# A gated three-branch trunk on eight cores: the second factor of the short convolution as seven products, own token ranges, other orders in three stages, the last six chunks by token halves

## What was changed

The inputs of branches A and B are computed on their own token ranges, less of the halo. The products `ab` move from plain chunks to `seven`, with their results in rows `ext(0)`, `ext(1)`. VectorE's order in branch A changes, with fewer taps; in branch C, ScalarE's order of `cz` and `cs` and the place of a weight sum. The embedding products of layer 0 come in token halves within the next gate chunk. Statistics and banks of `next_gates` change. In layer 1 chunks 10 to 15 of the embedding stage are computed first for tokens 0 to 511, then for 512 to 1023, and each half is normalised and stored by itself. The side buffers become three.

```diff
-    SEVEN += [("az", _l, j) for j in range(4)]
+    SEVEN += [(name, _l, j) for j in range(4) for name in ("ab", "az")]
...
+R_A = [Rng(27, 353, 3), Rng(60, 342, 3)]
+R_B = [Rng(15, 357, 3), Rng(45, 347, 3)]
+LAST = range(10, 16)
+ENDS = [(oc, t) for t in range(2) for oc in LAST]
...
+                take(3, 3)
+                take(2, 6)
                 proj(("ng", 0), ("g", l, 0), 0, acc, (act_out, "xg"), R, (dve_out, "ngo", 0))
-                for t in range(3):
-                    stat(t)
-                proj(("ng", 1), ("g", l, 0), 1, acc, None, R, (dve_out, "ngo", 1))
+                stat(0, 6)
+                stat(1, 7)
+                proj(("ng", 1), ("g", l, 0), 1, acc, None, R, (dve_out, "ngo", 1), {5: lambda: stat(2, 6)})
...
-                    two_chunks("ax", j, R_in, act_out)
-                    two_chunks("ac", j, R_in, dve_out)
-                    two_chunks("ab", j, R_out, dve_out)
+                    two_chunks("ax", j, R_A[l], act_out)
+                    two_chunks("ac", j, R_A[l], dve_out)
+                    gate_seven(("ab", l, j), l)
                     gate_seven(("az", l, j), l)
...
-                    two_chunks("bu", j, R_in, act_out)
+                    two_chunks("bu", j, R_B[l], act_out)
...
+                if not last:
+                    for oc in range(16):
+                        between = {8: lambda: pp_half(oc - 1, 0)} if oc else {}
+                        proj(("pg", l, oc), ..., between)
+                        if oc:
+                            pp_half(oc - 1, 1)
...
+                for i, (oc, t) in enumerate(ENDS):
+                    R_t.lo, R_t.nt = LO + t * 512, 1
+                    proj(("pg", l, oc, t), ...)
+                    ...
...
                 cs(0)
+                cs(1)
                 cz(3)
-                for u in range(1, 8):
-                    cs(u)
-                    if u + 3 < 8:
-                        cz(u + 3)
+                cs(2)
+                cs(3)
+                cz(4)
+                cs(4)
+                cz(5)
+                cs(5)
+                cz(6)
+                cs(6)
+                cz(7)
+                cs(7)
...
                     gated(0, us[0])
                     conv(1)
+                    wsums(("ab", l, j))
                     gated(1, us[1])
-                    conv(1)
+                    wsums(az)
+                    c22(("ab", l, j), ext(1))
+                    c12(("ab", l, j), ext(0))
                     ab(0, us[0])
-                    wsums(az)
                     conv(1)
                     ab(1, us[1])
                     if j == 3:
                         wsums(("mg", l, 0, 0, 0))
-                        conv(2)
+                        conv(1)
                     else:
-                        conv(6)
+                        conv(4)
...
                     branch_c(u - 1)
-                    if u == 6:
+                    if u == 5:
                         wsums(("mg", l, 2, 0, 0))
...
-            W.wait_ge(act_out, "fin_rs")
-            for k in range(16):
-                row = hrow(k)[:, 0:TOK]
-                ... ob, k
+                def end_out(t, ks):
+                    W.wait_ge(act_out, "fin_rs", t)
+                    for k in ks:
+                        row = hrow(k)[:, t * 512:t * 512 + 512]
+                        ... ob, k, t
+                for i, (oc, t) in enumerate(ENDS):
+                    ... pt, h2 on 512 tokens
+                    if i >= 9:
+                        end_out(0, (range(0, 5), range(5, 10), range(10, 16))[i - 9])
+                end_out(1, range(16))
```

More of the change, by code:

```diff
@@ L117, in build_pass @@
         ring = ec(nc.sbuf_tensor("ring", [128, 3, 4, 8, 128], BF16))
-        side = ec(nc.sbuf_tensor("side", [128, 2, 2, 256], BF16))
+        side = ec(nc.sbuf_tensor("side", [128, 3, 2, 256], BF16))
         par = ec(nc.sbuf_tensor("par_s", [128, NPAR], F32))
@@ L146, in build_pass @@
         ring_in = [count(f"ring_in{i}", 16) for i in range(3)]
-        side_in = [count(f"side_in{i}", 16) for i in range(2)]
+        side_in = [count(f"side_in{i}", 16) for i in range(3)]
         out_done = [count(f"out_done{i}", 16) for i in range(4)]
@@ L329, in weight, with proj @@
                 return ring[:, s, 2 * c + k // 8, k % 8, :]
-            def proj(group, block, c, src, src_ready, R, by):
+            def proj(group, block, c, src, src_ready, R, by, between={}):
                 b = bank_of[group] = take(R.nt)
@@ L335, in proj @@
                 for k in range(16):
+                    if k in between:
+                        between[k]()
                     lhsT = weight(block, k, c)
@@ L442, in next_gates, with stat @@
                 R = R_L[l][0]
-                def stat(t):
-                    b = bank_of["ns", t] = take(1)
+                def stat(t, b):
+                    bank_of["ns", t] = take(1, b)
                     claim(b, 1, (act_out, "nlog", t))
@@ L563, in pe_program, with pp, pp_half @@
                     gF = bank_of["fin",] = take(2)
-                    claim(gF, 2, (act_out, "fin_ln"))
+                    claim(gF, 2, (act_out, "fin_ln", 1))
                     busy.update((gF, gF + 1))
+                def pp(oc, lo, n, nt, *name):
+                    q = oc // 2
+                    s = place["pp", l, q]
+                    W.wait_ge(side_in[s], "pp", l, q)
+                    W.wait_ge(p_in, l)
+                    b = bank_of[name] = take(nt)
+                    claim(b, nt, (dve_out, "pt", *name[1:]))
+                    for k in range(2):
+                        for t in range(nt):
+                            mm = te.matmul(out=psa[:, b + t, 0:n], lhsT=side[:, s, k, (oc % 2) * 128:(oc % 2) * 128 + 128], rhs=pTs[:, k, lo + t * n:lo + t * n + n], start=(k == 0), stop=(k == 1))
+                    mm_done.then_inc(mm, *name)
+                    new_left_by["pp", l, q] = ("mm", *name)
+                if not last:
+                    def pp_half(oc, i):
+                        pp(oc, i * Th, Th // 2, 2, "pp", l, oc, i)
+                    for oc in range(16):
+                        between = {8: lambda: pp_half(oc - 1, 0)} if oc else {}
+                        proj(("pg", l, oc), ("pg", l, oc // 2), oc % 2, xn, (act_out, "xh", l), R_out, (act_out, "pg", l, oc), between)
+                        if oc:
+                            pp_half(oc - 1, 1)
+                    pp_half(15, 0)
+                    pp_half(15, 1)
+                    continue
                 def square_sum(kk):
@@ L573, in square_sum @@
                         sq = half(slot[:, 5, :], (kk // 2) % 2)
-                    for t in range(R_out.nt):
-                        lo = t * R_out.n
-                        mm = sum_parts(gF, t, ones[:, :], sq[:, lo:lo + R_out.n], kk == 0, kk == 15)
+                    for t in range(2):
+                        mm = sum_parts(gF, t, ones[:, :], sq[:, t * 512:t * 512 + 512], kk == 0, False)
                     mm_done.then_inc(mm, "osq", kk)
[L579 to L598, removed]
@@ L599, in pe_program, with end_sum @@
-            square_sum(14)
-            square_sum(15)
+                def end_sum(i):
+                    oc, t = ENDS[i]
+                    W.wait_ge(act_out, "osq", oc, t)
+                    mm_done.then_inc(sum_parts(gF, t, ones[:, :], end_sq(i), False, oc == 15), "osq", oc, t)
+                for oc in range(LAST[0]):
+                    proj(("pg", l, oc), ("pg", l, oc // 2), oc % 2, xn, (act_out, "xh", l), R_out, (act_out, "pg", l, oc))
+                    if oc:
+                        pp(oc - 1, 0, 512, 2, "pp", l, oc - 1)
+                    if oc >= 2:
+                        square_sum(oc - 2)
@@ new lines, in pe_program @@
+                for i, (oc, t) in enumerate(ENDS):
+                    R_t = Rng(LO, 512, 2)
+                    R_t.lo, R_t.nt = LO + t * 512, 1
+                    proj(("pg", l, oc, t), ("pg", l, oc // 2), oc % 2, xn, (act_out, "xh", l), R_t, (act_out, "pg", l, oc, t))
+                    if i == 0:
+                        pp(oc - 1, 0, 512, 2, "pp", l, oc - 1)
+                        square_sum(oc - 2)
+                    else:
+                        pp(ENDS[i - 1][0], ENDS[i - 1][1] * 512, 512, 1, "pp", l, *ENDS[i - 1])
+                    if i == 1:
+                        square_sum(LAST[0] - 1)
+                    elif i >= 2:
+                        end_sum(i - 2)
@@ L603, in act_program @@
+                pp(15, 512, 512, 1, "pp", l, 15, 1)
+                end_sum(10)
+                end_sum(11)
         def act_program(sc):
@@ L667, in second, with trows, seven @@
                     act_out.then_inc(sc.activation(out=Tt[:, i0:i0 + 2, MID:TL], in_=Tt[:, i0:i0 + 2, MID:TL], func=func), "e2", blk)
-                def seven(blk, i0, func, free, between=None):
+                def trows(i0):
+                    return [TF(i)[:, LO:TL] for i in (i0, i0 + 1)]
```

(141 more changed lines are left out.)

40 lines of the change are left out of this document (22 added, 18 removed).

## What the kernel has to compute

```python
xn = rms_norm(h, norm_g)
proj = einsum("bsd,dc->bsc", xn, w_in)      # D=2048 -> 9 slices of 1024 + 3 gates of 2048
a_in, a_b, a_c, a_z, b_in, b_z, c_val, c_gate, c_z, gates = split(proj)
# A: gated short convolution, 3 taps
y_a = a_b * causal_dwconv(a_c * a_in, conv_a_w) * silu(a_z)
# B: trailing means over 2, 4, 8, 16 tokens minus the token, grouped linear map
y_b = grouped_linear(multiscale_pool(b_in) - b_in) * pool_scale * silu(b_z)
# C: 31 taps, LayerNorm
y_c = silu(layer_norm(causal_dwconv(c_val * sigmoid(c_gate), conv_c_w) + conv_c_b)) * silu(c_z)
merged = sum over branches of sigmoid(gate_n) * (y_n @ w_branch_out[n])
h = h + merged @ w_o
h = h + sigmoid(h @ w_ple_gate) * (p[i] @ w_ple_proj)
# two such layers, BATCH 4, SEQ 2048, then a last rms_norm
```

## Where the time went without the edit

| | |
|---|---|
| median of 3 runs | 2564.47 us |
| profiled execution: its own time, span of its slowest core | 2565.35 us, 2563.7 us |
| PE (TensorE matmul) busy | 2468.0 us, 96% |
| DVE (VectorE) busy | 1702.1 us, 66% |
| ACT (ScalarE) busy | 574.4 us, 22% |
| chain of waits, share of PE | 94% |
| granted TensorE clock, mean of cores | 0.987 to 0.990 |

### Profiler output for the unedited kernel

How to read it: one execution, slowest core, us unless ns; L and a number is a source line. 1 busy time by engine, 2 the same in 40 slices (tenths; PEclk the granted TensorE clock), 3 DMA queues, 4 the chain that set the end, 5 groups by cost and what they waited for, 6 DMA issues and landing times.

```text
span 2563.7 us, 42013 instructions; the slowest of 8 cores (2558.2 to 2563.7 us)
## 1 busy us (share of the span) xinstructions
PE 2468.0 (96%) x17692; PEld 1725.2 (67%) x17692; DVE 1702.1 (66%) x1747; ACT 574.4 (22%) x737; POOL 108.7 (4%) x208
## 2 busy tenths in 40 slices
PE   5999999999999989999999999999999998999994
PEld 2666668776777667786656666667677755768641
DVE  5788878887783544653458988788869544465334
ACT  3101112222213222223330011122122233212211
POOL 0000000000000000000000000000000000000000
PEclk8999999999999999999999999999999999999997
DMA  8433434443344334675544344444444443457433
GB/s 195 78 71 68 81 69 81 83 85 73 67 83 83 66 66 83 148 161 109 125 101 79 70 83 73 76 83 83 89 73 81 82 77 70 83 124 181 84 65 131
DMA packets 50007, 234.80 MB, mean 92 GB/s; under 512 B 4896, under 2 KB 20256, under 8 KB 27552
## 3 DMA queue, kind: packets, MB, share of 16 engines
q0 software_dynamic: 29632, 188.77, 40.0%
q1 hardware_dynamic: 19136, 41.87, 4.9%
q10 hardware_dynamic: 1056, 1.48, 0.2%
HBM read 403.83 MB, written 17.04 MB: 164 GB/s over the span
## 4 chain that ended last, share of the span: by engine, by line
PE 94%; DVE 2%; ACT 1%; issue 1%; DMA 1%; DVEq 0%; ACTq 0%; SPq 0%
PE psa L341 40%; PE psa L374 38%; PE psa L486 13%; PE psa L346 1%; PE psa L428 1%; PE psa L596 1%; DMA big<-xT 1%; DVE big L850 0%; ACT big L616 0%; DVE big L1336 0%; DVE big L961 0%; PE psa L522 0%; ACT Tt L667 0%; DVE yb L1198 0%; DVE Tt L1336 0%
## 5 line engine op out<-in xcount | busy, mean ns | idle before, releaser
L341 PE MATMUL psa<-xn,ring 128*128 128x352 bf16 (+2 forms) x6016 | 986.2, 325 | 5.7 <-DVE yb L1198 4.1
L341 PEld LDWEIGHTS psa<-xn,ring 128*128 128x128 bf16 x6016 | 584.5, 97 | 402.3 <-issue 9.0
L961 DVE SCALAR_TENSOR_TENSOR big<-big,par_s 128x1056 f32<-128x1056 bf16 (+1 forms) x480 | 623.9, 1300 | 12.5
L850 DVE TENSOR_TENSOR Tt<-psa,Tt 128x528 f32<-128x528 f32 (+5 forms) x256 | 230.4, 904 | 394.0 <-ACT psa L619 166.0
L486 PE MATMUL psa<-yb,ring 128*128 128x352 bf16 (+1 forms) x1920 | 343.4, 339 | 0.0
L619 ACT ACTIVATE psa<-psa 128x528 f32<-128x528 f32 (+1 forms) x240 | 141.3, 589 | 817.4 <-PE psa L374 817.4
L374 PE MATMUL psa<-big 128*128 128x264 bf16 (+1 forms) x2560 | 300.1, 276 | 14.4 <-ACT psa L619 9.0
L374 PE MATMUL psa<-big,ring 128*128 128x264 bf16 (+1 forms) x2560 | 309.8, 274 | 0.0
L486 PEld LDWEIGHTS psa<-yb,ring 128*128 128x128 bf16 x1920 | 186.5, 97 | 149.5
L374 PEld LDWEIGHTS psa<-big 128*128 128x128 bf16 x2560 | 250.7, 98 | 51.2 <-issue 15.7
L374 PEld LDWEIGHTS psa<-big,ring 128*128 128x128 bf16 x2560 | 250.1, 98 | 33.6
(11 more groups left out here) (107 smaller groups left out, 1385.9 us busy)
## 6 DMA issues: line engine op xcount, KB each, us to landing
ring<-w_in POOLq DMA_DIRECT2D x118, 1024.0 KB, 8.1
ring<-w_branch_out POOLq DMA_DIRECT2D x24, 1024.0 KB, 8.1
ring<-w_o POOLq DMA_DIRECT2D x16, 1024.0 KB, 10.7
ring<-w_ple_gate POOLq DMA_DIRECT2D x16, 1024.0 KB, 8.9
big<-xT SPq DMA_DIRECT2D x10, 724.0 KB, 14.7
h_keep<-big SPq DMA_DIRECT2D x8, 528.0 KB, 9.9
big<-h_keep SPq DMA_DIRECT2D x8, 512.0 KB, 15.6
outT<-big SPq DMA_DIRECT2D x8, 512.0 KB, 3.7
```

The costliest lines, as they stand in the source:

```text
L341: mm = te.matmul(out=psa[:, b + t, 0:R.n], lhsT=lhsT, rhs=src[:, k, lo:lo + R.n], start=(k == 0), stop=(k == 15))
L850: dve_out.then_inc(v.tensor_tensor(out=out, in0=in0, in1=in1, op=op), *name)
L961: ins = v.scalar_tensor_tensor(out=d if k < 30 else V(i)[:, LO:TL], in0=src, scalar=w, in1=d, op0=ALU.mult, op1=ALU.add)
```

## A guess before measuring

TensorE was taken to bound the kernel (busy 2468.0 of 2563.7 us); savings of 6 + 8 + 14 + 7 + 3 + 15 = 53 us, less a few us for VectorE's tight order, gave 2514 us, range 2502 to 2532.

## Timing with the edit

New time over old: 1.0077, so slower.

The change made the kernel slower, by about 0.4%. Over 15 runs the median is 2595.81 us and the ratio 1.0077 [1.0049, 1.0105]; in seven of these runs one pair of cores worked at a granted clock of 0.98 and the time was 2594.84 to 2598.80 us, in two more four cores were slower still (2703.83 and 2800.32 us), and the other six lie between 2573.74 and 2576.57 us. Run again unaltered beside the experiments it took 2574.86 us against 2565.5 us, 9.4 us more. The ratio there, 1.0017 [0.9989, 1.0045], doesn't exclude 1 by itself. But nine of the ten runs lie between 2573.46 and 2575.80 us, and no run of the kernel before, in any of the three sets, lies between 2566.2 and 2588 us.

What follows compares the result with a forecast made beforehand.

Steps and rivals of the forecast that it cites:

- The embedding stages were to save 3 us of small waits: Embedding stages: interleaving the embedding products was to save some 3 us of small waits.
- The other side: Strongest way to no gain: new blocks stall TensorE, losing clock; 56 us over eight blocks, about 2568 us; slower 0.03.
- The seven products were to save 6 us: Branch A's second factor, two plain chunks made one block of seven products: about 6 us over eight blocks.
- The own token ranges were to save 8 us: Own ranges of x, C and u cut 9 or 10 columns from 1536 matmuls, 5 from 768: about 8 us.
- The waits of branch C were to give 14 us: Third branch: TensorE's waits for weight sums and ScalarE's copy, with slow matmuls, 9 us per layer; 14 us recovered in both.
- Ahead of layer 1, 7 us: Before layer 1: the wait of 4.31 us goes, with an estimated 3 us of slower matmuls behind it: 7 us.
- The tail was to shrink by 15 us, to 22: Last matmul to end, 37 us: one half scaled early, half-length norm chain, leaving about 22 us, 15 us saved.
- Chances: Whole kernel against the one before: faster 0.94, same 0.03, slower 0.03.

## Afterwards

### Why the prediction was wrong

It said 2514 us, from a sum of 53 us saved, and the kernel took 2574.86 us against 2565.5 us, 9.4 us more. The main cause of the measured outcome: in the two stages that add the per-layer embedding, the new orders made TensorE wait, and these stages grew by 21.5 and 19.3 us, 40.8 us in all. In both, ScalarE's program has the square of an older chunk behind the sigmoid of the present one, which isn't ready until the chunk ends. With nothing but the squares put ahead of the sigmoids the kernel took 2545.02 us, 29.8 us less. In layer 0 each gate chunk also got the same three PSUM banks as the chunk before it, and TensorE had to wait until ScalarE had read them; giving the chunks two sets in turn took off a further 11.4 us. With both, the two stages took 134.4 and 131.3 us, where they took 137.3 and 130.9 us before the change.

Point by point:

- **The embedding stages were to save 3 us of small waits.** This is the step that failed. The small waits did go once the new ones were mended (layer 0's stage then took 2.9 us less than before), but the prediction took the new waits of these stages at nothing: it asked what a new order makes TensorE wait for in branch A only. The main one could be read from the diff: on ScalarE the line of the sigmoid stands above the line of the square, and TensorE sums that square before its next chunk.
- **The other side, "each new block stalls TensorE on the weight sums or joins", some 7 us in each of eight, about 2568 us.** A stall came, but of 1.2 to 5.5 us, some 18 us in all, and not on weight sums or joins: TensorE waited for the PSUM banks of the chunk before, which VectorE read only after a tap of the long convolution and the weight sums. The stall, with the slower matmuls behind the two long ones, ate the columns saved. With the read of those banks put ahead of both the kernel took 2559.14 us, 15.7 us less than the change. That 2568 us lies near the measured time is luck: the blocks stalled for less than half of those 56 us, and most of the loss was in the embedding stages.
- **The seven products were to save 6 us.** They saved more, 13.6 us: the size was wrong by more than a factor of two. The prediction divided busy time by count, 122.7 ns for a matmul of 264 columns. But rows of 16 matmuls overlap in the timeline: each row is 1.96 to 1.98 us long, and the next starts 1.80 or 1.81 us after it. One block by its starts, before and in the change (core 5; x288 is six chunks, four of 362 columns and two of 352, x192 is four of 353):

```profile
219.14 44.37 PE L341 MATMUL psa<-xn,ring 128*128 128x362 bf16 x288
263.35 1.98 PE L374 MATMUL psa<-xn,ring 128*128 128x264 bf16 x16
```

```profile
228.17 29.28 PE L349 MATMUL psa<-xn,ring 128*128 128x353 bf16 x192
257.29 1.97 PE L382 MATMUL psa<-xn,ring 128*128 128x264 bf16 x16
260.45 3.76 PE L382 MATMUL psa<-big 128*128 128x264 bf16 x32 [1.19 <-DVE Tt L940]
...
271.27 1.97 PE L382 MATMUL psa<-xn,ring 128*128 128x264 bf16 x16
```

From 257.29 to 271.27 us is 13.98 us, of which 1.35 us is the wait (the second product would have begun 1.81 us after the first): 12.63 us for 112 matmuls, 112.8 ns each. Plain chunks of 352 columns take 14.43 us. The columns saved are then 1.80 us a block, 1.60 in layer 1, 13.6 us in all. With the plain chunks put back the kernel took 2566.95 us, 7.9 us less than the change: 13.6 us of columns were given up, and more than that in waits was gained. The Trainium skill, "TensorE: Matmul & The Clock Gate", section "Back-to-back issue gap", gives the gap of one isolated matmul at 2.4 GHz as N/2.4 + 2.5 ns; for 264 columns that is an estimate of 112.5 ns. The trace agrees, here in a stream of matmuls (112.8 ns).
- **The own token ranges were to save 8 us.** Right: four chunks at 353 columns take 29.12 us where 362 took 29.78 (two took 14.89). In layer 1, with 342 columns in place of 352, four chunks take 28.08 us for 28.86. With branch B's ranges that makes an estimated 7 us.
- **The waits of branch C were to give 14 us.** Right in kind, and a little low: 9.1 and 8.5 us, slow matmuls included.
- **Ahead of layer 1, 7 us.** Half of it came: the wait within the gates went, and their stretch took 33.4 us for 36.8. But a wait of 8.80 us appeared ahead of them, counted in layer 0's embedding stage above, and the first 48 matmuls behind it took 8.99 us where they had taken 7.38.
- **The tail was to shrink by 15 us, to 22.** It shrank by 12.0, to 24.5 us: the last sixteen half rows took 10.7 us (2557.52 to 2568.21), near the estimate, but the chain ahead of them was not halved: ScalarE's table load for the norm factor takes 1.28 us in both kernels, and five rows of the first half stood between the last two additions on VectorE.
- **Chances.** 0.94 for faster was far too sure for a change that rewrites the order of three engines in five stages; with all three waits mended the same change takes 2517.99 us, 47.5 us less than the kernel before, so it was mostly the waits added, and not the sum of what was removed, that the forecast lacked. That this comes within 4 us of the forecast is partly luck: 7.6 us too little for the seven products stand against 3 to 4 us too much for the tail and as much for the stretch ahead of layer 1.

Two further places of the Trainium skill bear on the main cause. "PSUM — Partial Sum Buffer", section "Engine vs sequencer instructions", says that the queues of ScalarE and VectorE are strictly first in, first out. The trace agrees: a square that had its data since about 2500.5 us started only at 2504.21, behind the sigmoid ahead of it, and TensorE stood 0.93 us for it. "Perfetto Trace Analysis", section "Matmuls", says that independent groups of matmuls should rotate through different banks so that the evacuation of one overlaps the next. The trace agrees: the gate chunks waited 0.84 to 0.98 us each without the rotation, and not at all with it.

### What to carry to other kernels

When a change reorders work, walk each in-order engine's list for one chunk, and ask of every instruction whether what stands ahead of it can be ready earlier; work on old data goes ahead of the read that must wait for the present chunk, and the read that frees a PSUM bank goes ahead of sums that are needed later. When several groups share the banks by age, print which bank each gets: one more short group per chunk can turn a rotation into a fixed place. And size a block by the differences of its starts in the timeline, not by busy time over count.

### What the runs showed of the hardware

After a wait of 5.2 or 5.5 us the next 32 matmuls took 6.34 and 6.04 us on core 5 instead of 3.76 and 3.66 (4.95 us behind the second on core 0): the granted clock of those stretches was 0.81 (194.98 to 204.00 us) and 0.82 (1468.3 to 1477 us), which lies between the two levels of 1.2 and 2.4 GHz. The slow time did not grow with the wait: behind the wait of 8.80 us 48 matmuls took 8.99 us, where the kernel before took 7.38 us for them. With the bank read put first, the shorter wait ahead of the new block differed by layer: 1.85 us left the next 32 matmuls at 3.76 us, 2.19 us made them take 5.32 us instead of 3.65. Waits of 0.84 to 1.35 us that came once in a chunk or half chunk, with at least 3.5 us of matmuls between them, left no slow matmuls behind them. But three such waits within 5 us (1.42, 0.96 and 1.37 us, with four matmuls after each) did: the next 48 matmuls took 9.82 us for 7.38. So in these runs a wait of more than 5 us, or short ones close together, cost 1.3 to 2.6 us beyond itself, and the same short waits spread out cost only themselves.
